# Attention key blocks folded in pairs, with the running factor made on TensorE

**Trace summary.** How to read it: one execution, slowest core, us unless ns; L and a number is a source line. 1 busy time by engine, 2 the same in 40 slices (tenths; PEclk the granted TensorE clock), 3 DMA queues, 4 the chain that set the end, 5 groups by cost and what they waited for, 6 DMA issues and landing times.

```text
span 2044.2 us, 35005 instructions; the slowest of 8 cores (2020.4 to 2044.2 us)
## 1 busy us (share of the span) xinstructions
PE 1543.9 (76%) x9320; PEld 724.8 (35%) x9320; DVE 1304.7 (64%) x2612; ACT 1083.7 (53%) x1557; POOL 648.5 (32%) x488
## 2 busy tenths in 40 slices
PE   0797789877986897764667777879977689867887
PEld 0333343443443443442233332333333233323333
DVE  3353566567767664655577775678855688654872
ACT  0043335754484567655346755569865678850340
POOL 1253555245433210532243221332212312123433
PEclk9776768768989898766878888889988799978898
DMA  9865546344544441233356655423453233534631
GB/s 259 236 171 123 151 134 173 114 148 120 148 142 118 111 129 44 60 96 105 121 106 141 134 129 168 134 65 105 134 155 111 78 94 106 156 102 138 209 121 42
DMA packets 152562, 262.21 MB, mean 128 GB/s; under 512 B 27875, under 2 KB 58900, under 8 KB 149046
## 3 DMA queue, kind: packets, MB, share of 16 engines
q1 hardware_dynamic: 142118, 237.67, 38.2%
q0 software_dynamic: 9680, 18.12, 6.1%
q10 hardware_dynamic: 576, 4.19, 0.7%
HBM read 230.14 MB, written 47.91 MB: 136 GB/s over the span
## 4 chain that ended last, share of the span: by engine, by line
PE 40%; DVE 29%; issue 15%; DMA 6%; ACT 6%; DVEq 1%; POOL 1%; SPq 1%; ACTq 0%; POOLq 0%
PE PP L888 35%; DVE OACC L1528 6%; DVE ARENA L1525 6%; DVE ARENA L1531 5%; DVE ARENA L1528 5%; PE PP L892 4%; ACT ARENA L1327 2%; DMA KT<-w_ada 2%; DMA ARENA<-wd_s 2%; DVE ARENA L1807 2%; ACT SP L1327 1%; ACT ES L1327 1%; ACT WT L1327 1%; DVE FA L1525 1%; DVE ARENA L1534 1%
## 5 line engine op out<-in xcount | busy, mean ns | idle before, releaser
L888 PE MATMUL PP<-ARENA 128*128 128x512 bf16 (+5 forms) x4176 | 978.5, 387 | 196.2 <-DVE ARENA L1528 59.6
L2052 POOL TENSOR_TENSOR ARENA<-ARENA 128x512 f32<-128x512 f32 (+3 forms) x286 | 439.9, 1541 | 982.0 <-DVE ARENA L1525 404.4
L888 PEld LDWEIGHTS PP<-ARENA 128*128 128x128 bf16 (+2 forms) x4176 | 402.2, 104 | 725.2 <-issue 453.5
L1327 ACT ACTIVATE ES<-PP 128x1024 f32<-128x1024 f32 (+3 forms) x320 | 286.0, 894 | 327.9 <-PE PP L892 204.8
L1327 ACT ACTIVATE ARENA<-ARENA 128x512 f32<-128x512 f32 (+2 forms) x394 | 221.4, 562 | 338.6 <-DVE ARENA L1809 211.5
L1327 ACT ACTIVATE WT<-PP 128x1024 bf16<-128x1024 f32 (+3 forms) x320 | 285.5, 892 | 24.9 <-PE PP L892 23.9
L1327 ACT ACTIVATE SP<-ES 128x1024 bf16<-128x1024 f32 (+3 forms) x320 | 297.4, 929 | 0.1
L1528 DVE TENSOR_TENSOR OACC<-OACC,FA 128x512 f32<-128x512 f32 (+3 forms) x304 | 226.1, 744 | 31.8 <-DVE FA L1525 0.3
L888 PE MATMUL PP<-QT,KT 64*128 64x512 bf16 (+3 forms) x640 | 131.4, 394 | 129.0 <-ACT WT L1327 127.7
L1528 DVE TENSOR_TENSOR OACC<-OACC,PP 128x512 f32<-128x512 f32 (+3 forms) x304 | 183.5, 604 | 33.0 <-DVE OACC L1528 1.8
L892 PE MATMUL PP<-SP,CBF 128*128 128x512 bf16 (+3 forms) x640 | 194.1, 389 | 6.8 <-ACT SP L1327 6.1
(11 more groups left out here) (109 smaller groups left out, 1129.4 us busy)
## 6 DMA issues: line engine op xcount, KB each, us to landing
ARENA<-wd_s SPq DMA_DIRECT2D x132, 256.0 KB, 3.2
ARENA<-wg_s SPq DMA_DIRECT2D x66, 256.0 KB, 2.7
ARENA<-wu_s SPq DMA_DIRECT2D x66, 256.0 KB, 2.7
ARENA<-w_ada SPq DMA_DIRECT2D x64, 256.0 KB, 4.0
ARENA<-xt SPq DMA_DIRECT2D x48, 256.0 KB, 3.8
ARENA<-w_down SPq DMA_DIRECT2D x44, 256.0 KB, 3.5
h_s<-ARENA SPq DMA_DIRECT2D x72, 128.0 KB, 3.5
ARENA<-wtm_s SPq DMA_DIRECT2D x9, 1024.0 KB, 6.6
```

What stands on the lines that cost most here:

```text
L888: return e.matmul(out, lhsT=lhsT, rhs=rhs, start=start, stop=stop)
L1327: return e.activation(out=out, in_=in_, func=func, bias=bias, scale=scale)
L2052: return e.tensor_tensor(out=out, in0=in0, in1=in1, op=op)
```

**Starting point.**

| what | value |
|---|---|
| time, median of 3 | 2036.4 us (2027.84 to 2067.74) |
| the profiled execution: its own time | 2046.05 us |
| its span, the slowest core | 2044.2 us |
| granted TensorE clock of that core | 0.838 |
| busy, TensorE matmul | 1543.9 us (76%) |
| busy, VectorE | 1304.7 us (64%) |
| busy, ScalarE | 1083.7 us (53%) |
| busy, GpSimd | 648.5 us (32%) |

**Reference program.**

```python
# D_MODEL 1024, BATCH 4, SEQ 4096; 8 stick-breaking heads x 64, 4 GLA heads, D_FF 2816
def stick_breaking_attention(q, k, v):      # for each block of 128 queries
    z = einsum('bhqd,bhkd->bhqk', qi, kf) * scale
    causal = key_pos[None, :] < q_pos[:, None]
    log_beta = log_sigmoid(z)
    log_one_minus = where(causal, log_sigmoid(-z), 0.0)
    tail = cumsum(log_one_minus, axis=3, reverse=True) - log_one_minus
    w = where(causal, exp(log_beta + tail), 0.0)
    return einsum('bhqk,bhkd->bhqd', w, vf)

h = x * (1.0 + scale_a) + shift_a
y = hybrid_mixer(h, ...)                     # projection, attention | GLA, head RMSNorm, w_out
x = layer_norm(ALPHA * x + (1.0 + gate_a) * y, ln1_g, ln1_b)
h = x * (1.0 + scale_f) + shift_f
y = conv_glu_ffn(h, ...)
x = layer_norm(ALPHA * x + (1.0 + gate_f) * y, ln2_g, ln2_b)
```

**Change tried.** Key blocks are taken in pairs, the later block of a pair first. The earlier block gets the sum of `SP` over the whole later block added to its logits on TensorE (`carry`), so its weights already hold the later block's factor. Both blocks' outputs accumulate in PSUM. The ones of the 65th column become minus ones, and a small matmul adds one, so that this column holds the factor itself. VectorE folds once in each pair, with two operations instead of twice three. `SP` has two buffers; `FA` and `SQA` are gone.

The gain and bias of the first LayerNorm are multiplied into the modulation, which therefore reads the rows without them; GpSimd applies them to the rows afterwards, for the residual. The constants of the plan are other numbers.

```diff
-UNIT_US = 1.396
+UNIT_US = 1.815
-PAUSE_US = {"dT": 6.0, "dO": 12.0, "hn": 2.0, ... "dX": 16.9, ...}
+PAUSE_US = {"dT": 6.0, "dO": 21.4, "hn": 1.4, ... "dX": 9.532, ...}
...
-UNITS = [Unit(t, hp, kb) for t in range(4) for hp in range(4) for kb in range(8 * t + 8)]
+UNITS = [Unit(t, hp, 2 * m + 1 - x) for t in range(4) for hp in range(4) for m in range(4 * t + 4) for x in range(2)]
...
-    SP = sb("SP", [P, 2, 512], BF16)
+    SP = [sb(f"SP{i}", [P, 2, 512], BF16) for i in range(2)]
...
+        def carry(u):
+            un = UNITS[u]
+            e.wait_ge(sm["c_e"], u + 1)
+            for h in range(2):
+                more(ZZ[u % 2][:, h, 0:un.N], NEG1, SP[(u + 1) % 2][:, h, 0:un.N])
...
-            if u >= 1:
-                e.wait_ge(sm["c_m"], CM_END[u - 1])
+            elif un.late:
+                e.wait_ge(sm["c_m"], CM_END[u - 1])
...
-                    i = mm(PO2[:, h, q * 65:(q + 1) * 65], WT[:, h, q * 128:(q + 1) * 128],
-                           VA[:, un.kb, 2 * un.hp + h, :], True, True)
+                    i = e.matmul(PO2[:, h, q * 65:(q + 1) * 65], lhsT=WT[:, h, q * 128:(q + 1) * 128],
+                                 rhs=VA[:, un.kb, 2 * un.hp + h, :], start=un.late and q == 0, stop=True, ...)
+            if not un.late and un.kb > 0:
+                for h in range(2):
+                    left = PO2[:, h, 0:un.nq * 65].rearrange("p (q x) -> p q x", x=65)[:, :, 64]
+                    i = more(left, NEG1, NEGU[:, 127:128].to_broadcast([P, un.nq]))
...
             if n + 2 < NU:
                 z(n + 2)
+            if n + 1 < NU and not UNITS[n + 1].late:
+                carry(n + 1)
             if n < NU:
                 av(n)
...
-            if 0 <= n < NU:
+            if 0 <= n < NU and not UNITS[n].late:
...
-                    F = FA[:, :, 0:un.nq]
-                    vts(F, po[:, :, :, 64], -1.0, 1.0, ALU.mult, ALU.add).then_inc(sm["c_m"], 1)
-                    e.wait_ge(sm["c_m"], k0 + 1)
-                    vtt(oa, oa, F.unsqueeze(3).to_broadcast([P, 2, un.nq, 64]), ALU.mult).then_inc(sm["c_m"], 1)
+                    left = po[:, :, :, 64].unsqueeze(3).to_broadcast([P, 2, un.nq, 64])
+                    vtt(oa, oa, left, ALU.mult).then_inc(sm["c_m"], 1)
...
         def dX(t, kc):
-                e.wait_ge(sm["s_gb"], 2 * (LN_IX[("dS", t, j)] + 1))
+                e.wait_ge(sm["s_ap"], 2 * (LN_IX[("dS", t, j)] + 1))
...
+            vtt(LNB, LNB, MODP[:, 32:40], ALU.mult).then_inc(sm["mod2"], 1)
+            vtt(MODP[:, 24:32], MODP[:, 24:32], LNB, ALU.add).then_inc(sm["mod2"], 1)
+            vtt(MODP[:, 32:40], MODP[:, 32:40], LNG, ALU.mult).then_inc(sm["mod2"], 1)
...
-            elif k == "dN":
-                ln_gain(("dS",) + arg[1:], LN1G, LN1B)
+            elif k == "dX" and arg[2] == 7:
+                e.wait_ge(full[B[arg]], K[arg] + 1)
+                for j in range(4):
+                    ln_gain(("dS", arg[1], j), LN1G, LN1B)
```

More of the change, by code:

```diff
@@ L35 @@
 JOB_US = 2.972
-UNIT_US = 1.396
+UNIT_US = 1.815
 UNIT_MIN_US = 5.093
-AHEAD = 0.03
+AHEAD = 0.036
 MG_LATE = 2
-SIDE = 0.4
-PREP_W = {'p0': 1.0, 'p1': 1.0, 'p2': 0.85, 'p3': 1.0}
+SIDE = 0.372
+PREP_W = {'p0': 1.0, 'p1': 1.0, 'p2': 0.75, 'p3': 1.0}
 BND = {'b1': 0.12, 'b2': 0.32, 'b3': 0.62}
@@ L44 @@
 HOLD_US = {
-    "tm": 1.61, "R": 7.5, "hr": 7.5, "hz": 4.165, "u": 3.255, "cb": 3.5, "qb": 4.0, "eG": 2.395, "eU": 2.125,
-    "fm": 0.98, "x": 1.498, "dO": 1.4}
+    "tm": 1.369, "R": 7.5, "hr": 7.5, "hz": 4.165, "u": 3.255, "cb": 3.5, "qb": 4.0, "eG": 4.08, "eU": 0.444,
+    "fm": 1.333, "x": 1.773, "dO": 1.4}
 ACT_LAG = {
-    "sr": 3.0, "g2": 1.5, "g4": 1.05, "g13": 0.0, "eA": 0.0, "dR": 0.96, "fR": 0.902, "he": 0.5, "hw": 0.196}
+    "sr": 3.0, "g2": 3.447, "g4": 1.25, "g13": 0.5, "eA": 4.0, "dR": 8, "fR": 1.373, "he": 3.461, "hw": 0.617}
 DVE_LAG = {
-    "srm": 6.166, "hc": 0.925, "g5": 0.0, "g12": 0.0, "g14": 0.0, "dN": 0.15, "fN": 0.575, "dS": 0.0, "fS": 0.0,
+    "srm": 2.316, "hc": 0.786, "g5": 0.0, "g12": 0.0, "g14": 0.5, "dN": 3, "fN": 0.0, "dS": 0.5, "fS": 0.0,
     "eM": 0.0, "fU": 0.0}
 POOL_LAG = {'dN': 0.0, 'fN': 0.0, 'eA': 0.0, 'hc': 0.0, 'pr': 0.0}
-SP_LAG = {'unit': 6.354, 'hc': 0.035, 'hl': 0.5, 'pr': 0.965, 'fW': 0.5, 'dK': 1.035}
+SP_LAG = {'unit': 5.782, 'hc': 0.035, 'hl': 0.607, 'pr': 0.965, 'fW': 0.5, 'dK': 0.224}
 PAUSE_US = {
-    "dT": 6.0, "dO": 12.0, "hn": 2.0, "hv": 0.909, "dX": 16.9, "hT": 12.0, "hX": 8.5, "fD": 0.41}
+    "dT": 6.0, "dO": 21.4, "hn": 1.4, "hv": 0.909, "dX": 9.532, "hT": 12.0, "hX": 8.5, "fD": 0.41}
 STEP_W = {
-    "fm": 1.15, "tm": 0.865, "hfm": 0.623, "hr": 1.495, "dT": 0.0, "dO": 0.93, "dX": 1.088, "eG": 0.91, "eU": 0.93,
-    "fD": 0.65, "hz": 0.52, "hn": 0.233, "hv": 0.0, "hT": 0.0, "hO": 1.0, "hX": 0.3, "hG": 0.25, "mg": 0.4,
-    "sw": 0.5}
+    "fm": 1.15, "tm": 0.865, "hfm": 0.61, "hr": 1.271, "dT": 0.0, "dO": 0.93, "dX": 1.088, "eG": 0.91, "eU": 0.93,
+    "fD": 0.655, "hz": 0.52, "hn": 0.548, "hv": 0.0, "hT": 0.0, "hO": 1.2, "hX": 0.3, "hG": 0.675, "mg": 0.296,
+    "sw": 0.375}
 class Unit:
@@ L68, in __init__ @@
         self.N = 128 * self.nq
-        self.last = kb == 8 * t + 7
+        self.late = kb % 2 == 1
+        self.first = kb == 1
+        self.last = kb == 8 * t + 6
         self.f = 4 * t + hp
-UNITS = [Unit(t, hp, kb) for t in range(4) for hp in range(4) for kb in range(8 * t + 8)]
+UNITS = [Unit(t, hp, 2 * m + 1 - x) for t in range(4) for hp in range(4) for m in range(4 * t + 4) for x in range(2)]
 NU = len(UNITS)
@@ L76 @@
 for _u in UNITS:
-    CM_END.append((CM_END[-1] if CM_END else 0) + (1 if _u.kb == 0 else 3))
+    CM_END.append((CM_END[-1] if CM_END else 0) + (0 if _u.late else 1 if _u.kb == 0 else 2))
 LAST_OF = {u.f: n for n, u in enumerate(UNITS) if u.last}
@@ L552 @@
         LN_IX[_s[1]] = len(LN_IX)
-for _items, _kind in ((ACT_ITEMS, "R"), (DVE_ITEMS, "N"), (POOL_ITEMS, "N")):
+for _items, _kind in ((ACT_ITEMS, "R"), (DVE_ITEMS, "N")):
     assert list(LN_IX) == [(s[0][0] + "S",) + s[1:] for k, s in _items if k == "S" and s[0] in ("d" + _kind, "f" + _kind)]
+GB_IX = {}
+for _k, _s in POOL_ITEMS:
+    if _k == "S" and _s[0] == "fN":
+        GB_IX[("fS",) + _s[1:]] = len(GB_IX)
+    if _k == "S" and _s[0] == "dX" and _s[2] == 7:
+        for _j in range(4):
+            GB_IX[("dS", _s[1], _j)] = len(GB_IX)
 LN_PREV = {}
@@ L672, in build_program @@
     ES = sb("ES", [P, 2, 512], F32)
-    SP = sb("SP", [P, 2, 512], BF16)
+    SP = [sb(f"SP{i}", [P, 2, 512], BF16) for i in range(2)]
     WT = sb("WT", [P, 2, 512], BF16)
     OACC = [sb(f"OACC{i}", [P, 2, 4, 64], F32) for i in range(2)]
-    SQA = sb("SQA", [P, 2, 4, 64], F32)
     ONA = [sb(f"ONA{i}", [P, 4, 128], BF16) for i in range(2)]
@@ L686, in build_program @@
     GQH = sb("GQH", [P, 2, 32], F32)
-    FA = sb("FA", [P, 2, 4], F32)
     FS = sb("FS", [P, 8], F32)
@@ L696, in build_program @@
     BADA = SMALL[:, S_BADA:S_BADA + 48]
+    LNG, LNB = BADA[:, 16:24], BADA[:, 40:48]
     SEL1, SEL0 = SMALL[:, S_SEL:S_SEL + 1], SMALL[:, S_SEL + 1:S_SEL + 2]
@@ L846, in build_program @@
          "ld_wd0", "ld_wd1", "ld_wd2", "ld_wd3", "st_o0", "st_o1", "st_o2", "st_o3", "st_o4", "st_o5", "st_fm0", "st_fm1", "st_fm2", "st_tm", "lb_fm0", "lb_fm1", "lb_fm2", "lb_tm", "ld_wk", "ld_gain",
-         "hl", "hn", "hm", "hfd", "hfa", "hfp", "st_onh", "ld_onh"])
+         "hl", "hn", "hm", "hfd", "hfa", "st_onh", "ld_onh"])
     sm = {n: nc.alloc_semaphore(n) for n in sem_names}
@@ L918, in z @@
                     e.wait_ge(free[b], HEAD_CNT[b])
-            if un.kb == 0:
+            if un.first:
                 key = ("fm", un.t, f"Q{un.hp}", 0)
                 e.wait_ge(free[B[key]], K[key] + 1)
-            if un.diag and (un.kb - 8 * un.t) % 4 == 0:
+            if un.diag and (un.kb - 8 * un.t) % 4 == 1:
                 key = ("fm", un.t, f"K{un.hp}", (un.kb - 8 * un.t) // 4)
@@ L938, in neg @@
             for h in range(2):
-                i = more(ZZ[u % 2][:, h, 0:un.N], NEGU, SP[:, h, 0:un.N])
+                i = more(ZZ[u % 2][:, h, 0:un.N], NEGU, SP[u % 2][:, h, 0:un.N])
             i.then_inc(sm["c_n"], 1)
+        def carry(u):
[3 more added lines that the diff above has]
+                more(ZZ[u % 2][:, h, 0:un.N], NEG1, SP[(u + 1) % 2][:, h, 0:un.N])
         def av(u):
@@ L944, in av @@
             e.wait_ge(sm["c_w"], u + 1)
-            if u >= 1:
+            if u == 0:
+                e.wait_ge(sm["su_pool"], 8)
+            elif un.late:
                 e.wait_ge(sm["c_m"], CM_END[u - 1])
-            else:
-                e.wait_ge(sm["su_pool"], 8)
             if u == U_FIRST[1] + 8:
@@ L958, in av @@
                 for q in range(un.nq):
-                    i = mm(PO2[:, h, q * 65:(q + 1) * 65], WT[:, h, q * 128:(q + 1) * 128],
-                           VA[:, un.kb, 2 * un.hp + h, :], True, True)
+                    i = e.matmul(PO2[:, h, q * 65:(q + 1) * 65], lhsT=WT[:, h, q * 128:(q + 1) * 128],
```

(57 more changed lines are left out.)

**Forecast.** TensorE and VectorE were taken to hand the path to each other, neither full. From 2036 us, minus 125 for VectorE's relief, plus 80 for added matmuls, minus 5 for the norm, gives 1986 us; range 1940 to 2035 us.

**Effect.** The kernel now needs 5.0% less time.

The changed kernel takes 1929.2 us (median of 4 runs, 1927.7 to 1937.4) against 2032.8 us (median of 3, 2027.8 to 2036.4; with a fourth run at 2067.7 it is 2034.6). The gain is 104 us. The ratio is 0.9501, with a 95% interval of 0.9459 to 0.9543: 5.0% faster.

What follows compares the result with a forecast made beforehand.

Steps and rivals of the forecast that it cites:

- the added matmuls: On TensorE: `carry` 97 us and 288 small matmuls at most 58; of these 155 us about 80 lengthen the path.
- The norm part: Norm's gain and bias leave the way to the transposes, mostly at the last tile: a few us, 5 in the sum.
- VectorE's relief: Less folding on VectorE: about 80 us off accumulator and factor, perhaps 45 off waits for banks; 125 us together.
- the freed work: On VectorE: folding costs 459 us; pairs and copies remain afterwards, so some 254 us go.
- The forecast's way to the slower side: TensorE's queue: all 155 us land on the path, only about 100 come back; about 2090 us; slower by over 2%: 0.10.

**Why the prediction was right in direction and wrong in size.**

The main cause of the measured gain of 104 us (2032.8 to 1929.2 us) is that folding two key blocks at once takes 249 us of work off VectorE, the engine that empties TensorE's few free banks. With two multiplies per pair (219 us) put back on VectorE, and nothing else changed, the kernel took 2006.6 instead of 1929.2 us: 77 us of the 104 went, some 60 of them as TensorE idle time (413 to 475 us) and the rest as busy time, with its clock lower.

The forecast of 1986 us lay 57 us too high. Two steps of its sum failed most: the added matmuls were given 80 us and cost 24, and the plan's new constants, worth 50 us, were given nothing. The norm part erred the other way.

- *The forecast: VectorE's relief brings 125 us, first at the accumulator, then as banks that are emptied sooner.* The mechanism is shown. With the load put back, TensorE's waits behind VectorE's bank-emptying operations rose (91.9 to 114.0 us for the largest group). The load itself is worth 77 us. A further part, that TensorE no longer waits for a fold between two units, can't be priced apart; those waits went from 26.7 to about 4 us. That the freed work was forecast as 254 us and measured as 249 is partly luck: the folds' own rows fell by 287 us (459 to 172), and other VectorE operations took 38 us more, among them a group of 88 small ones, of 226 ns each on core 7 before and 329 ns after.
- *The forecast: the added matmuls are 155 us, and about 80 of them lengthen the path.* This is the term that was mis-sized most. Their rows hold 275.3 - 194.1 = 81 us for `carry` and 29 us for the small ones (170 ns each), 110 together. Rows overlap one another: leaving the matmuls out took 53 us off TensorE's busy time and only 24 us off the kernel, since TensorE's idle time grew from 413 to 446 us. They fill gaps.
- *The clock* was missing from the forecast. The same 3,408 matmuls of 512 columns took 407 ns on average on core 7 before and 395 ns after, 868.5 and 831.6 us. The granted clock is an average over times at 1.2 and at 2.4 GHz. Over the runs it was higher where TensorE's idle time was shorter: 522 us idle at 0.868 (before), 475 at 0.883 (VectorE's load put back), 446 at 0.887 (without the added matmuls), 413 at 0.895 (the changed kernel) and 390 at 0.904 (the norm part put back). No run changed the clock alone, so what it is worth apart stays open. The Trainium skill, in "TensorE: Matmul & The Clock Gate", section "Loop structure matters more than you think", says that whether matmuls stay warm is determined by the loop nest. The trace agrees in part: TensorE's own order was the same with VectorE's load put back, and its clock still fell, from about 0.90 to between 0.883 and 0.890, so here how soon VectorE empties the banks counts too.
- *The plan's constants stood in no term of the sum.* This step was left out. With all of them as before, the changed kernel took 1978.9 us, 50 us more; alone in the kernel before they gave some 20 us. They are worth more after the change than before it. With only the lags of ScalarE, VectorE and SyncE put back the kernel took some 1972 to 1976 us, so most of their share is the order of the other engines' work.
- *The forecast: the LayerNorm part gives a few us at the last tile.* The sign was wrong. With it put back alone the kernel took 1891.1 us, 38 us less. The forecast priced a wait of the last tile's transposes for GpSimd that the trace of the kernel before doesn't have, and it didn't look at what stands in GpSimd's queue behind the transposes: four rows' gain and bias, at 2.4 us an operation, ahead of the feed-forward's products. VectorE's waits for GpSimd are 39.1 us with the part and 13.8 us without. Behind the attention this made 12 of the 38 us; the other 26 came in the attention's stretch.
- *The forecast's way to the slower side, 2090 us: the matmuls land on the path and VectorE's time turns idle.* It didn't come. TensorE's waits behind ScalarE's weights fell by 38 us, from 127.7 to 89.9, but that is not the folding's doing: with the constants alone they were 95.9 us, with VectorE's load put back 89.3, and with only the lags as before 132.2. New lags shortened them.

The single differences (77 for the load, 50 for the constants, -24 for the matmuls, -38 for the norm) don't add up to 104 us. Each was measured from the changed kernel, and they interact: the constants alone give some 20 us in the old kernel and 50 in the new one. How the rest divides stays open.

**What to carry to other kernels.**

Where two engines hand a few buffers back and forth, price a trade between them by what the receiving engine's gaps take up, not by its busy time: here 110 us of matmul rows bought 249 us of VectorE time for 24 us. When a diff also changes the order of the work, give that order a term of its own. And when work is moved off a critical wait, look at what it now stands in front of in its engine's queue: here 19 us of it stood ahead of the next stage's first product in each tile, and the kernel was 38 us faster with the work back where it caused one wait of 10 us. Before pricing a wait that a change removes, look for that wait in the trace.

**What the runs showed of the hardware.**

The multiply of the accumulator became cheaper by taking its factor from PSUM. Before, both inputs lay in SBUF; after, one lies in PSUM. Before (two rows, the second is the fold's add) and after; columns are the least, median and greatest ns, then the first and last start:

```profile
L1528 DVE TENSOR_TENSOR OACC<-OACC,FA x304: 291/692/2883, 111.2 to 1828.3; 128x512 f32<-128x512 f32 x104, 128x384 f32<-128x384 f32 x16, 128x256 f32<-128x256 f32 x16, 128x128 f32<-128x128 f32 x16
L1528 DVE TENSOR_TENSOR OACC<-OACC,PP x304: 286/687/690, 112.0 to 1828.7; 128x512 f32<-128x512 f32 x104, 128x384 f32<-128x384 f32 x16, 128x256 f32<-128x256 f32 x16, 128x128 f32<-128x128 f32 x16
```

```profile
L1552 DVE TENSOR_TENSOR OACC<-OACC,PP x288: 275/686/690, 114.0 to 1703.9; 128x512 f32<-128x512 f32 x96, 128x384 f32<-128x384 f32 x16, 128x256 f32<-128x256 f32 x16, 128x128 f32<-128x128 f32 x16
```

The medians are alike (692 and 687 ns), but with two SBUF inputs single operations took up to 2883 ns, and with one PSUM input none took over 690. In the mean that is 744 against 604 ns, 43 us over 304 operations. The stand-in multiplies of two SBUF inputs, too, took up to 2824 ns.

The trace shows when they are long. Of the 208 multiplies of 128x512 in the kernel before (core 0), 56 ran while GpSimd was computing: these took 1276 ns in the mean. The other 152 took at most 694 ns. All of the 38 that took over 720 ns are among the 56. The adds with one PSUM input stayed at or under 690 ns, with GpSimd computing or not. Operations with one tensor in SBUF could be long as well: a scaling of 128x1024 took between 812 ns (median) and 2816 ns, the long ones all beside GpSimd. The Trainium skill, "GPSIMD Engine Reference", section "Key points", says that GpSimd shares its SBUF interfaces with VectorE, with contention for VectorE's instructions that have two SBUF inputs. The overlap of the 38 long multiplies with GpSimd's work agrees with it; no run took GpSimd's work away.
